# The expert stage of an encoder layer: sixteen unrolled experts rewritten as a hardware loop of seven passes and a tail of two

**Trace summary.** One profiled execution on the slowest core, in us unless ns is written; L12 is line 12 of the kernel. 1 busy time (PEld: TensorE's weight loads), 2 busy tenths in 40 slices (PEclk: granted clock), 3 DMA queues, 4 the chain that ended last, 5 costly groups with the idle time before them and its releaser, 6 DMA issues. The chain is left out here.

```text
span 2796.2 us, 43645 instructions
## 1 busy us (share of the span) xinstructions
PE 2587.3 (93%) x17109; PEld 2306.3 (82%) x17109; DVE 1370.7 (49%) x2623; ACT 1094.5 (39%) x2144; POOL 329.2 (12%) x429
## 2 busy tenths in 40 slices
PE   7999999957999879999999369999999999999997
PEld 6887799946888657888888369999999999999996
DVE  5535610035666634333333555555555555555553
ACT  5533211124666533332232134444444444444442
POOL 2000000012434301111111100000000000000000
PEclk9999999979999989999999679999999999999999
DMA  5212111157766431211111336666666666666662
GB/s 170 87 65 65 60 58 61 47 149 212 179 176 174 125 139 48 89 61 61 61 61 65 109 121 211 209 204 207 210 211 198 211 203 208 205 206 205 204 209 67
DMA packets 295232, 392.16 MB, mean 140 GB/s; under 512 B 24192, under 2 KB 236160, under 8 KB 295040
## 3 DMA queue, kind: packets, MB, share of 16 engines
q1 hardware_dynamic: 285824, 355.96, 40.1%
q0 software_dynamic: 9216, 33.56, 4.8%
HBM read 324.19 MB, written 65.27 MB: 139 GB/s over the span
## 5 line engine op out<-in xcount | busy, mean ns | idle before, releaser
L2214 PE MATMUL moe_pg<-moe_xh,moe_guh 128*128 128x256 f32 x2048 | 582.7, 285 | 4.5 <-DVE moe_xl L2302 4.5
L2214 PE MATMUL moe_pg<-moe_xh,moe_gul 128*128 128x256 f32 x2048 | 580.3, 283 | 0.0
L2214 PE MATMUL moe_pg<-moe_xl,moe_guh 128*128 128x256 f32 x2048 | 580.2, 283 | 0.0
L2214 PEld LDWEIGHTS moe_pg<-moe_xh,moe_guh 128*128 128x128 f32 x2048 | 393.4, 192 | 14.5 <-DVE moe_xl L2302 11.3
L2214 PEld LDWEIGHTS moe_pg<-moe_xl,moe_guh 128*128 128x128 f32 x2048 | 393.5, 192 | 3.2
L2214 PEld LDWEIGHTS moe_pg<-moe_xh,moe_gul 128*128 128x128 f32 x2048 | 393.5, 192 | 0.0
L2291 DVE TENSOR_TENSOR moe_gul<-lists_gu,moe_guh 128x2048 fp32r<-128x2048 f32 x128 | 293.5, 2293 | 178.2 <-ACT moe_guh L2239 178.2
L2239 ACT ACTIVATE moe_guh<-lists_gu 128x2048 fp32r<-128x2048 f32 x128 | 243.1, 1900 | 57.4 <-PEq L2172 57.4
L2261 ACT ACTIVATE moe_gs<-moe_pg 128x256 f32<-128x256 f32 x128 | 49.2, 384 | 526.9 <-PE moe_pg L2214 526.9
L2201 PE MATMUL moe_py<-moe_wdh,moe_hh 128*128 128x512 f32 x512 | 205.1, 401 | 0.0
L2201 PE MATMUL moe_py<-moe_wdl,moe_hh 128*128 128x512 f32 x512 | 200.4, 391 | 0.0
(11 more groups left out here) (400 smaller groups left out, 5282.2 us busy)
## 6 DMA issues: line engine op xcount, KB each, us to landing
lists_gu<-in_w_exp_gate SPq DMA_DIRECT2D x64, 1024.0 KB, 5.1
lists_gu<-in_w_exp_up SPq DMA_DIRECT2D x64, 1024.0 KB, 7.8
lists_wd<-in_w_exp_down SPq DMA_DIRECT2D x64, 1024.0 KB, 4.8
proj_w<-in_w_in SPq DMA_DIRECT2D x11, 1024.0 KB, 6.1
scratch_wide<-proj_wide SPq DMA_DIRECT2D x64, 128.0 KB, 1.7
mix_qk<-scratch_qkT SPq DMA_DIRECT2D x16, 512.0 KB, 3.8
mix_nm<-scratch_negM SPq DMA_DIRECT2D x32, 256.0 KB, 6.1
mix_ei<-scratch_eiT SPq DMA_DIRECT2D x32, 256.0 KB, 6.4
```

Of the source, the lines that this page charges most:

```text
L2214: mm = pe.matmul(pg[f % 2][:, q, :], w[f % RING][:, q, c, :], x[b][:, c, :], start=(c == 0 and n == 0), stop=(c == KD - 1 and n == 2))
```

**Starting point.**

| | before |
|---|---|
| median of 3 runs | 2797.95 us |
| lowest, highest | 2797.62, 2800.7 us |
| profiled execution, its own time | 2797.95 us |
| its span | 2796.2 us |
| granted TensorE clock, mean | 0.966 |
| PE, PEld, DVE, ACT, POOL busy share | 93%, 82%, 49%, 39%, 12% |
| instructions in the trace | 43645 |
| instruction queues: packets, MB | 131, 2.15 and 61, 0.50 |

**Task.**

```python
D_MODEL = 1024; SEQ = 2048; N_EXPERTS = 16; EXPERT_FF = 1024; CAPACITY_FACTOR = 2

def expert_choice_ffn(h, w_router, b_router, w_gate, w_up, w_down):
    B, S, _ = h.shape
    C = CAPACITY_FACTOR * S // N_EXPERTS
    logits = (h @ w_router).astype(jnp.float32) + b_router.astype(jnp.float32)
    aff = jax.nn.softmax(logits, axis=-1)
    gval, idx = lax.top_k(jnp.swapaxes(aff, 1, 2), C)
    bidx = jnp.arange(B)[:, None, None]
    xe = h[bidx, idx]
    hid = jax.nn.silu(jnp.einsum('becd,edf->becf', xe, w_gate)) * jnp.einsum('becd,edf->becf', xe, w_up)
    ye = jnp.einsum('becf,efd->becd', hid, w_down) * gval[..., None].astype(h.dtype)
    return jnp.zeros_like(h).at[bidx, idx].add(ye)
...
        x = x + expert_choice_ffn(rmsnorm(x, norm_ffn_g[l]), w_router[l], b_router[l],
                                  w_exp_gate[l], w_exp_up[l], w_exp_down[l])
```

**Patch.** The helper that runs the experts on each engine puts experts 0 to 13 into a hardware loop of seven passes with two experts in each, and experts 14 and 15 behind it as before. In the loop the expert number is a register expression. The semaphore targets, the addresses of the weights in memory, the column of the index list and the column of the gate values are therefore computed by the sequencers. `has_list` is true in the loop and false for the two last experts, as it came out before. `p.hold(eng)` is a semaphore increment (`eng.sem_inc(self.held, 1)`) that follows a wait ahead of a transfer. The order of the work on every engine and the number of buffers are unchanged.

```diff
         def each(eng, body):
 
-            for e in range(EXPERTS):
-                body(e, e % 2, e == EXPERTS - 1)
+            with eng.Fori(0, EXPERTS // 2 - 1) as i:
+                for b in range(2):
+                    body(2 * i + b, b, False)
+            body(EXPERTS - 2, 0, False)
+            body(EXPERTS - 1, 1, True)
 
         def has_list(e):
 
-            return e + ls.READY < EXPERTS
+            return not isinstance(e, int)
...
                 sp.wait_ge(m["gul_ready"], e * FT + (4 + 2 * q + 2))
+                p.hold(sp)
                 for x, v in enumerate((wg_v, wu_v)):
-                    sp.dma_start(gu[q % 2][:, x], v[w_e:w_e + 1, :, :, at].rearrange("o p k f -> (o p) k f")).then_inc(gu_in[q % 2], 16)
+                    sp.dma_start(gu[q % 2][:, x], v[bass.ds(w_e, 1), :, :, at].rearrange("o p k f -> (o p) k f")).then_inc(gu_in[q % 2], 16)
                 sp.wait_ge(m["wdl_ready"], e * FT + (4 + 2 * q + 2))
-                sp.dma_start(wd[q % 2][:], wd_v[w_e:w_e + 1, :, 2 * w_q:2 * w_q + 2].rearrange("o p f d -> (o p) f d")).then_inc(wd_in[q % 2], 16)
-
-            for e in range(EXPERTS - 1):
+                p.hold(sp)
+                sp.dma_start(wd[q % 2][:], wd_v[bass.ds(w_e, 1), :, 2 * w_q:2 * w_q + 2].rearrange("o p f d -> (o p) f d")).then_inc(wd_in[q % 2], 16)
+
+            with sp.Fori(0, EXPERTS - 1) as e:
                 for q in range(FT // 2):
                     load(e, q, e if q < 2 else e + 1, (q + 2) % (FT // 2))
...
             def gather(e, b):
-                pool.tensor_copy(now[b][:], idx[:, :, e:e + 1].rearrange("p h o -> p (h o)")).then_inc(m["now_ready"], 1)
+                pool.tensor_copy(now[b][:], idx[:, :, bass.ds(e, 1)].rearrange("p h o -> p (h o)")).then_inc(m["now_ready"], 1)
                 pool.wait_ge(m["now_ready"], e + 1)
+                p.hold(pool)
...
                     pool.wait_ge(m["idx_ready"], e + 1 if has_list(e) else EXPERTS - ls.READY + 1)
+                    p.hold(pool)
                     gather(e + 1, 1 - b)
                 pool.wait_ge(m["ye_act"], 2 + e * 2 + 2)
                 pool.wait_ge(m["ye_dve"], 2 + e * 2 + 2)
+                p.hold(pool)
...
                     act.activation(ye[0][:, half * HALF:(half + 1) * HALF], py[half][:], ACT.Copy,
-                                   scale=gval[:, 0, e:e + 1]).then_inc(m["ye_act"], 1)
+                                   scale=gval[:, 0, bass.ds(e, 1)]).then_inc(m["ye_act"], 1)
...
-                    dve.tensor_scalar(ye[1][:, half * HALF:(half + 1) * HALF], py[2 + half][:], gval[:, 1, e:e + 1],
+                    dve.tensor_scalar(ye[1][:, half * HALF:(half + 1) * HALF], py[2 + half][:], gval[:, 1, bass.ds(e, 1)],
                                       None, ALU.mult).then_inc(m["ye_dve"], 1)
```

**Forecast.** The prediction took TensorE to bound the expert stage; 4.9 us for computed waits and 1.8 us for jumps made 6.7 us, from 2797.95 to about 2804.5 us, range 2798.5 to 2816 us.

**Effect.** Run time went up by 1.0%.

| | before | after |
|---|---|---|
| median | 2798.59 us (4 runs) | 2829.39 us (4 runs) |
| lowest, highest | 2797.62, 2800.7 us | 2822.58, 2832.05 us |
| ratio, 95% interval | | 1.0105 [1.0085, 1.0126] |
| profiled execution, its own time | 2797.95 us | 2828.95 us |
| its span, mean granted clock | 2796.2 us, 0.966 | 2827.2 us, 0.961 |

The change costs 30.8 us. The page of the kernel after: its first line, the granted clock in 40 slices, and the row of instruction queue 8 (packets, MB).

A forecast was written before the change was run, and what follows sets the result against it.

The forecast's parts named there:

- What bounds the stage: Expert stage, roughly 1,030 us: TensorE bounds the time, so the change can only add.
- 2.7 us of waits: Expert stage: TensorE's waits, in 13 places, all on the next expert's last low token part; the most that could be gained.
- the full payment: Expert boundary, path gs, hid, hh, guh, gul, xl of 6.1 us: TensorE already stands 0.20 us, so delay there is paid in full.
- The price of a jump: TensorE's loop, six jumps back and one entry: 0.25 us times seven, 1.8 us, taken from the projection's idle times.
- The rival that came true: TensorE's jump over more than a thousand matmuls refills instructions late: 2 us each, 2815 us; no separate chance given.
- The computed waits: Expert boundaries: sequencers work out wait targets and addresses from a counter, 0.2 to 0.5 us each, 0.35 likely; 14 give 4.9 us.
- Slower was the likelier side: Whole kernel: slower 56%, within 0.2% 40%, faster 4%.

**Why the prediction was wrong.**

**The main cause.** The kernel became 30.8 us slower because TensorE jumps back six times over a pass of 2,211 instructions, which it has to fetch again from memory at each jump. The matmuls stood 3.05 to 4.60 us each time, 21.8 us in all, where 0.21 us had stood before. After each stall the granted clock was at its half level for some microseconds, which made the six experts behind them 10.8 us longer. With TensorE alone unrolled again, and all other engines looped, the kernel took 2798.99 us, the time of before; with TensorE alone looped it took 2824.78 us. With a pass of one expert (about 1,106 instructions, 13 jumps back, all matmuls kept, but with the tokens of expert 0 for every expert) it took 2803.07 us, and with the same tokens and two experts a pass 2823.77 us. The first of these last two had 76 packets on instruction queue 8, the second 147. The straight code of before was fetched too, in 131 packets, and TensorE never stood for issue in the expert stage: what costs is a jump to code that has to be fetched first.

The Trainium skill, page "Runtime: NRT & Kernel Launch", section "Instruction fetch mechanics", says that TensorE has room for 2,048 instructions, refilled in blocks of 256, and that a taken branch whose target lies outside the current window of two blocks has to wait for a DMA. The traces agree on the block: in the kernel before, 58 packets of 16,384 B came in the first 14 experts, which are 15,036 instructions of TensorE. They agree on the wait as well: new fetches and a stall at each jump over 2,211. Two things differ. A pass of about 1,700, with a third of the gate and up products left out, was fetched anew although it is shorter than 2,048. And the passes of 1,106 (one expert) and 1,570 (the projection's loop) are longer than two blocks and were not fetched again, so here the measurement decides.

**What bounds the stage.** The prediction said that TensorE bounds the expert stage, that nothing in it can be gained beyond 2.7 us of waits, and that a delay of TensorE is paid in full. The bound and the full payment were right: the parts read off TensorE's own starts add up to 30.7 us, and the stage grew by 30.6 us from the first matmul of the first expert to that of the last. The 2.7 us hold from 1790 us on; from 1650 us on it is 3.1 us in 15 places. And one gain lay outside that account: before, the stage began at the half clock (0.89 as the mean from 1643 to 1660 us), and the changed kernel's did not (1.00 from 1643 to 1700 us), which gave 1.8 us back. Why the clock rose earlier there was not followed up.

**The price of a jump: the step that failed.** The prediction took 0.25 us for a jump, 1.8 us for seven, from two idle times of 0.24 us at the projection's products. It erred twice. Those two stand ahead of weight loads at 348.2 and 348.7 us, in the unrolled part before the loop, and the matmuls have none. The loop jumps back at 480.4 us, and the matmuls go on 0.12 us apart. From the page and the trace of the kernel before:

```profile
L316 PE MATMUL proj_pw<-proj_wh,proj_high 128*128 128x256 f32 (+1 forms) x640 | 178.8, 279 | 0.0
...
L316 PEld LDWEIGHTS proj_pw<-proj_wh,proj_high 128*128 128x128 f32 x640 | 121.4, 190 | 0.2 <-issue 0.2
```

```profile
L360 PEldq COMPARE_BRANCH  x2: 76/156/236, 480.4 to 571.2; - x2
```

And the prediction carried a price from one loop to another without asking for the length of the pass: about 1,570 instructions against 2,211. The true price was 3.4 us of stall and 1.8 us of half clock, 5.2 us a jump and twenty times the term: 20.5 us of stalls beyond the waits of before, and the 10.8 us, over six jumps. What would have shown it was in the trace before: queue 8 had a packet every 13 to 32 us up to 471 us, and none from there to 615 us, while the second pass of that loop ran (480.4 to 571.2 us). That loop was held over its one jump, and nothing said that a longer one would be.

**The rival that came true.** The way named for a much slower end, a jump over a long body that refills its instructions late, was the mechanism, but at 2 us a jump, a price taken from no row, it gave 2815 us. It left out that two fetches come one behind the other (the branch alone took 3.3 to 3.8 us, and the pass's first wait and the row behind it then stand 2.8 to 4.3 us apart), and it left out the clock.

**The computed waits.** The prediction gave them 0.35 us at 14 boundaries, 4.9 us, on the path through ScalarE and VectorE; no row stood behind the 0.35 us. Those engines' computed waits cost nothing: with all engines but TensorE looped, the 15 boundaries stood 0.20 us each as before. TensorE's own cost 0.17 us at each of the seven boundaries inside a pass, 1.2 us. The size of 0.35 us was met only in the run with one expert a pass, and there too on TensorE.

**The range.** 2798.5 to 2816 us held neither the median of 2829.39 us nor the lowest run of 2822.58 us. Slower was the likelier side, and it was slower.

**What stays open.** The pass of 1,570 was held and that of 1,700 was not; where in between it turns, and whether the length alone decides it, was not found, nor why the stalls at jumps with a third of the products left out were 7.3 to 8.5 us and not 2.6 to 4.6. The longer stalls of the changed kernel (4.01, 4.01, 4.60 us) go with longer packets behind the branch (1.65, 1.97, 2.27 us, against 1.04 to 1.37 us for the stalls of 3.05 to 3.07 us). That speaks for a share of the weight loads in them, but no run took the loads away.

**What to carry to other kernels.**

Before a loop is put around the work of a saturated engine, count the instructions of a pass and compare them with a loop that the same trace shows to be held; a matmul with its weight load counts as two. A pass that was held cost at most 0.35 us a jump, computed waits included, and no new fetches; one that wasn't cost TensorE 5 us a jump here. Loop the engines with idle time and leave the saturated one unrolled, or make its pass short enough.

**What the runs showed of the hardware that was not expected.**

- The branch is the row to look at: `COMPARE_BRANCH` on TensorE's queue took 0.21 to 0.24 us where the pass was held and 3.3 to 5.1 us where it wasn't. On ScalarE and VectorE it took 0.04 to 0.07 us in every run in which they had the loop.
- A stall of 3 us was enough to bring the half clock, seen after all six jumps; with TensorE alone looped it followed one of 2.64 us as well. The stalls of 0.55 us at 13 boundaries did not bring it.
- A loop can load a table anew in each pass. ScalarE's Silu has one table load in the stage before and seven after, of 1.28 us each:

```profile
L2269 ACT ACT_TABLE_LOAD  x7: 1283/1283/1283, 1649.3 to 2535.0; - x7
```

They lie in ScalarE's idle time: the run with ScalarE looped and TensorE unrolled has them as well and is as fast as before.
